# Mixture-of-experts block: y stores of the shared expert begun by ScalarE, down weights fetched two experts behind gate/up

## The chip, the cores and the metric

The kernel runs on one core of a Trainium2 chip. The metric is the device time of one execution in microseconds, and a change is judged by the median of several runs. The engines are PE (TensorE), ACT (ScalarE), DVE (VectorE), POOL (GpSimd) and SP (SyncE); SP computes nothing here and only begins DMAs and waits.

## The reference, cut to what matters

The program is a two-layer diffusion backbone block on 1024 latent tokens and 256 context tokens of width 1024. Each layer has a mixer and then a mixture of experts. Layer 0 sends all 1280 tokens through it, layer 1 only the 1024 latent ones. Both parts of the change lie in the mixture of experts:

```python
def swiglu(x, w1, w3, w2):
    return (jax.nn.silu(x @ w1) * (x @ w3)) @ w2

def moe(xf, router_w, router_b, w1, w3, w2, sw1, sw3, sw2):
    scores = jax.nn.sigmoid((xf @ router_w).astype(jnp.float32))
    _, idx = lax.top_k(scores + router_b.astype(jnp.float32), TOP_K)
    g = jnp.take_along_axis(scores, idx, axis=-1)
    g = g / (jnp.sum(g, axis=-1, keepdims=True) + 1e-20) * ROUTED_SCALE
    return routed_experts(xf, idx, g.astype(xf.dtype), w1, w3, w2) + swiglu(xf, sw1, sw3, sw2)
```

Six of 64 experts are taken per token (`TOP_K`), each with gate and up weights of 1024 x 256 and down weights of 256 x 1024 in float32, 1 MB each. A shared expert of the same shape sees every token. `routed_experts` sorts the (token, expert) pairs by expert and adds each expert's gated result to its tokens.

## The kernel before

Everything is float32. The program is a row of stages (Setup, Modulation, NormIn and so on); every engine runs its part of a stage, and all five meet at its end (L117, L2096). Two stages matter here, and each occurs once per layer.

**Route** (n = 10 tiles of 128 tokens in layer 0, 8 in layer 1). DVE works out the six experts of each token, counts per expert, and the place of every pair in a table; it then raises `placed`. POOL waits for `placed` and scatters each tile's pairs to `slot_table` in DRAM, n x 6 indirect DMAs of 128 rows of 8 bytes (L1464). Meanwhile PE and ACT compute the shared expert tile by tile. For tile t PE does the gate and up product (L1684), ACT takes its SiLU and a copy (L1537, L1538), POOL or DVE multiplies the two (L1446; POOL for tiles 0 to 2, DVE from 3 on, behind `placed`), PE transposes (L1478), ACT copies the result out (`h_out`, L1523), PE does the down product (L1697), and ACT copies y to one of two buffers in `bc` (`y_out`, L1529). In ACT's program the order within a round t is h_out(t-1), SiLU and copy of t, y_out(t-1). SP stores each y tile to DRAM (L1424); from tile 2 on the y copy waits until the store of two tiles earlier has landed (`ys`). PE's transposes and down product of a tile stand, in PE's program, around the gate/up product of the next one.

SP is in one queue: after the store of tile 3 it waits for `placed`, writes four columns of 128 int32 to `block_expert` in DRAM (L1428, one 4-byte element per partition), reads them back as registers (L1431), and loads the weights of the first `EARLY` = 4 experts (L1730 gate and up, L1734 down). Only then do the stores of tiles 4 and up follow.

**Experts.** Pairs are cut into units of 64 tokens of one expert, and two units make a block of 128 rows; 75 blocks in layer 0, 64 in layer 1. The experts' weights stand in a ring of five slots of 3 MB. The order within a block b is: POOL gathers rows for block b+3 (L1835) and adds block b-1's result to y (L1844), DVE transposes the rows (L1965), PE does gate/up of b (L1871, L1872, one for each of the two units) and then down of b-1. PE's first unit reads the ring; for the second unit ACT copies the weights to a held place, gate/up with `hold` (L1942, two copies) and down with `hold_down` (L1934). ACT's order in a block is h_out(b-1) (L1928), hold_down(b-1), SiLU of b (L1952), hold(b+1); both copies wait for the DMA of the weights.

SP refills the ring in a fixed order, with the experts numbered by rank. The gate/up load of rank r (2 MB) goes to the slot of rank r-5 and waits until that one's last gate/up product is done; the down load (1 MB) likewise waits for its slot's last down product. Behind each gate/up load comes the down load of a lower rank:

```python
        def refill(rank, slot):
            refill_gate_up(rank, slot)
            refill_down(rank - DOWN_LAG, (slot - DOWN_LAG) % RING)
```

`DOWN_LAG` is 3.

Of the kernel before, what the change touches and what calls it, by code (L numbers as in the profile page):

```python
# [6 lines left out]
F32, BF16, I32, U32 = mybir.dt.float32, mybir.dt.bfloat16, mybir.dt.int32, mybir.dt.uint32  # L7
# [5 lines left out]
P = 128  # L13
D = 1024
# [15 lines left out]
BANK = 512  # L30
# [20 lines left out]
SHARED_AT = 2 * SLOT  # L51
FIRST_SLOT = 3
EARLY = 4
DOWN_LAG = 3


class Machine:
# [75 lines left out]
def bcast(row, parts=P):  # L133

    return row.partition_broadcast(parts)
# [7 lines left out]
class Stage:  # L143
# [12 lines left out]
    def sync(self, sp):  # L156
        pass
# [4 lines left out]
    def act(self, act):  # L162
        pass
# [1219 lines left out]
class Route(Stage):  # L1383
# [30 lines left out]
    def sync(self, sp):  # L1414
        m, io, L, n = self.m, self.m.io, self.layer, self.n
        sp.dma_start(self.gt(self.BIAS, NE), bcast(io["router_b"][L])).then_inc(self.bias, 16)
        sp.wait_ge(self.default_made, 1)
        sp.dma_start(self.table_rows(), m.slots[:, :, :].rearrange("p b c -> p (b c)")).then_inc(self.default_stored, 16)
        for slot in range(RING):
            sp.sem_inc(self.experts.w_gu[slot])  # L1420
            sp.sem_inc(self.experts.w_down[slot])
        for t in range(n):
            sp.wait_ge(self.y_sb, t + 1)
            sp.dma_start(m.y[L][t * P:(t + 1) * P, :], m.bc[:, (t % 2) * D:(t % 2 + 1) * D]).then_inc(self.ys[t % 2], 16)  # L1424
            if t == 3:
                sp.wait_ge(self.placed, 1)
                for c in range(4):
                    sp.dma_start(m.block_expert[c:c + 1, :].rearrange("o b -> b o"),  # L1428
                                 self.gt(self.UNITS_I + c, 1).bitcast(I32)).then_inc(self.expert_out, 16)
                sp.wait_ge(self.expert_out, 64)  # L1430
                sp.dma_start(m.regs[0:1, 0:4 * P], m.block_expert.rearrange("c b -> (c b)").unsqueeze(0)).then_inc(self.regs_in, 16)  # L1431
                sp.wait_ge(self.regs_in, 16)
                for r in range(EARLY):
                    expert = self.experts.expert(sp, r)
                    self.experts.load_gate_up(sp, expert, r)
                    self.experts.load_down(sp, expert, r)
        sp.wait_ge(self.scattered, 16 * n * TOPK)
        sp.dma_start(m.slots[:, :, :].rearrange("p b c -> p (b c)"), self.table_rows()).then_inc(self.table, 16)
        for i in range(2):
            sp.wait_ge(self.ys[i], 8 * n)  # L1440
        sp.wait_ge(self.table, 16)
# [72 lines left out]
    def act(self, act):  # L1514
        m, a, n = self.m, self.nc.scalar, self.n
        a.activation(m.mx[:, self.SIG:self.SIG + n * NE], m.logits[:, 0:n, :].rearrange("p t e -> p (t e)"),
                     ACT.Sigmoid).then_inc(self.sig, 1)

        def h_out(t):
            act.wait_ge(self.h_t, t + 1)  # L1520
            if t:
                act.wait_ge(self.down, t)
            a.copy(m.st[:, D + 768:D + 1024], m.bank(2, 256)).then_inc(self.ht_sb, 1)  # L1523

        def y_out(t):
            act.wait_ge(self.down, t + 1)
            if t >= 2:
                act.wait_ge(self.ys[t % 2], 16 * (t // 2))
            a.copy(m.bc[:, (t % 2) * D:(t % 2 + 1) * D], m.ps[:, 3 * BANK:5 * BANK]).then_inc(self.y_sb, 1)  # L1529

        for t in range(n):
            if t:
                h_out(t - 1)
            act.wait_ge(self.gate_up, t + 1)
            if t:
                act.wait_ge(self.h_made, t)
            a.activation(m.st[:, D:D + 256], m.bank(t % 2)[:, 0:256], ACT.Silu).then_inc(self.silu_done, 1)  # L1537
            a.copy(m.st[:, D + 256:D + 512], m.bank(t % 2)[:, 256:512]).then_inc(self.silu_done, 1)  # L1538
            if t:
                y_out(t - 1)  # L1540
        h_out(n - 1)
        y_out(n - 1)
# [159 lines left out]
class Experts(Stage):  # L1702
# [72 lines left out]
    def sync(self, sp):  # L1775
# [5 lines left out]
        def refill_gate_up(rank, slot):  # L1781
            passes = last_pass(rank)
            expert = self.expert(sp, rank)
            sp.wait_ge(self.gate_up, passes)
            self.load_gate_up(sp, expert, slot)

        def refill_down(rank, slot):
            passes = last_pass(rank)
            expert = self.expert(sp, rank)
            sp.wait_ge(self.down, passes + 1)  # L1790
            self.load_down(sp, expert, slot)
# [5 lines that stand above are left out]
        sp.wait_ge(self.xl[0], 64)  # L1797
        for r in range(EARLY, RING):
            expert = self.expert(sp, r)
            self.load_gate_up(sp, expert, r)  # L1800
            self.load_down(sp, expert, r)
        for r in range(RING, RING + DOWN_LAG):
            refill_gate_up(r, r % RING)
        for r in range(RING + DOWN_LAG, 2 * RING):
            refill(r, r % RING)
# [3 lines left out]
        for r in range(NE // RING * RING, NE):  # L1809
            refill(r, r % RING)  # L1810
        for r in range(NE - DOWN_LAG, NE):
            refill_down(r, r % RING)
# [358 lines left out]
```

## Time and profile before

| | |
|---|---|
| runs | 3388.67, 3396.74, 3397.57 us; median 3396.74 |
| the profiled execution | 3391.56 us, of which the span of its records is 3389.8 |
| mean granted TensorE clock | 0.923 |
| busy share of the span | PE 84%, ACT 34%, DVE 32%, POOL 29% |
| moved by DMA | 710 MB, 209 GB/s in the mean |

The profile is of one execution. Its times are in microseconds from the start of the span. A busy share is a mean over stages with different limits. PE's ends are modelled, and what a group of instructions waited for is inferred from semaphore events; where the profile saw no local releaser it says "remote" or "issue".

### The profile page before, as it was taken

The page shows a single profiled execution, that of the slowest core. Times are in us where ns is not written, and L with a number is a line of the kernel's source. Part 1 is how long each engine was busy: PE and PEld are TensorE (multiplying, and loading weights), DVE is VectorE, ACT ScalarE, POOL GpSimd, SP SyncE. Part 2 cuts the span into 40 slices and gives each one's busy share as a digit, 9 for nine tenths or more (in the row PEclk, how much of TensorE's full clock was granted, in tenths as well). Part 3 has the DMA queues.
Part 4 walks back from the last instruction along what each step waited for, and adds up shares of the span by engine and source line. Part 5 has one row for each costly group of instructions (what it writes and reads, how often), then busy time and mean ns, then how long its engine had stood idle before and what let it go on. Part 6 is the DMA issues. An engine that isn't in the chain of part 4 may idle for free. (4 is left out here: it accounts for less than half of the span.)

```text
span 3389.8 us, 43944 instructions
## 1 busy us (share of the span) xinstructions
PE 2847.7 (84%) x12303; PEld 1230.4 (36%) x12304; DVE 1100.2 (32%) x1615; ACT 1150.5 (34%) x1310; POOL 995.4 (29%) x936
## 2 busy tenths in 40 slices
PE   4799769985799999889947998759867999999991
PEld 0345434432233333233314544325522333333330
DVE  0311203340333333223325634533412333333334
ACT  0211001111455555445531103541103555555550
POOL 0000000033455445445520000000053545445453
PEclk7899889997899999999978999989888999999995
DMA  7430156514698997998667100024145899999975
GB/s 310 161 130 0 58 188 236 199 37 164 235 316 271 328 322 221 339 360 303 190 201 265 36 0 1 1 59 162 59 138 206 287 331 360 368 355 361 361 247 214
DMA packets 150030, 710.08 MB, mean 209 GB/s; under 512 B 37998, under 2 KB 39306, under 8 KB 95428
## 3 DMA queue, kind: packets, MB, share of 16 engines
q1 hardware_dynamic: 94612, 569.37, 42.9%
q0 software_dynamic: 55344, 139.78, 16.5%
q8 instruction: 39, 0.64, 0.1%
q14 instruction: 35, 0.29, 0.0%
HBM read 623.08 MB, written 121.52 MB: 220 GB/s over the span
## 5 line engine op out<-in xcount | busy, mean ns | idle before, releaser
L1871 PE MATMUL ps<-arena,bc 128*64 x2224 | 984.6, 596 | 48.3 <-DVE bc L1965 20.5
L1872 PE MATMUL ps<-ht,bc 128*64 128x512 f32 x2224 | 984.9, 596 | 0.0
L1835 POOL DMA_INDIRECT bc<-h,kv x580 | 585.6, 1010 | 287.6 <-issue 184.0
L1871 PE MATMUL ps<-arena,st 128*64 x1112 | 525.5, 617 | 63.9 <-issue 56.0
L1942 ACT COPY ht<-arena 128x2048 f32 x282 | 521.8, 1897 | 156.1 <-issue 133.7
L1872 PE MATMUL ps<-ht,st 128*64 128x512 f32 x1112 | 525.5, 617 | 0.0
L1871 PEld LDWEIGHTS ps<-arena,bc 128*64 128x64 f32 x2224 | 295.2, 137 | 609.1 <-issue 605.2
L1934 ACT COPY ht<-arena 128x2048 f32 x139 | 264.2, 1900 | 122.3 <-DMA arena<-exp_w_down 109.2
L1871 PEld LDWEIGHTS ps<-arena,st 128*64 128x64 f32 x1112 | 157.1, 142 | 397.4 <-issue 397.4
L909 PE MATMUL ps<-arena 128*128 128x512 f32 x576 | 254.4, 600 | 50.8 <-DMA arena<-router_w 50.8
L1965 DVE STREAM_TRANSPOSE bc<-bc 128x1024 f32<-128x1024 f32 x141 | 289.9, 2056 | 18.8 <-DMA bc<-h,kv 18.8
L1872 PEld LDWEIGHTS ps<-ht,bc 128*64 128x64 f32 x2224 | 295.1, 137 | 0.0
L2005 DVE TENSOR_TENSOR st<-st,ps 128x256 f32<-128x256 f32 x139 | 58.5, 421 | 627.8 <-ACT st L1952 542.0
L1952 ACT ACTIVATE st<-ps 128x256 f32<-128x256 f32 x139 | 53.2, 383 | 459.3 <-PE ps L1872 418.7
L1844 POOL DMA_INDIRECT y<-gt,kv x70 | 113.5, 1621 | 318.3 <-issue 179.6
L1844 POOL DMA_INDIRECT y<-st,kv x69 | 111.9, 1621 | 323.0 <-issue 160.3
L909 PEld LDWEIGHTS ps<-arena 128*128 128x128 f32 x576 | 109.7, 193 | 185.1 <-issue 185.1
L447 PE MATMUL ps<-arena,ht 128*128 128x512 f32 (+1 forms) x448 | 167.3, 531 | 10.8 <-DMA arena<-od_w_in 5.8
L982 PE MATMUL ps<-ht,arena 128*128 128x512 f32 x384 | 165.1, 592 | 1.9 <-SPq L117 1.9
L1984 DVE TENSOR_SCALAR gt<-ps,slots 128x1024 f32<-128x1024 f32 x70 | 89.9, 1284 | 212.1 <-PE ps L1872 195.7
L1872 PEld LDWEIGHTS ps<-ht,st 128*64 128x64 f32 x1112 | 157.1, 142 | 0.0
L1984 DVE TENSOR_SCALAR st<-ps,slots 128x1024 f32<-128x1024 f32 x69 | 88.6, 1284 | 207.3 <-PE ps L1872 185.1
(251 smaller groups left out, 2805.0 us busy)
## 6 DMA issues: line engine op xcount, KB each, us to landing
arena<-exp_w_gate SPq DMA_DIRECT2D x128, 1024.0 KB
arena<-exp_w_up SPq DMA_DIRECT2D x128, 1024.0 KB
arena<-exp_w_down SPq DMA_DIRECT2D x128, 1024.0 KB
arena<-ada_w SPq DMA_DIRECT2D x8, 3072.0 KB
arena<-ada_w POOLq DMA_DIRECT2D x24, 1024.0 KB, 8.8
arena<-y SPq DMA_DIRECT2D x36, 512.0 KB, 7.7
xres<-st SPq DMA_DIRECT2D x28, 512.0 KB, 3.9
y<-gt SPq DMA_DIRECT2D x20, 512.0 KB, 5.6
```

Source lines behind the costliest of these rows:

```text
L447: last = te.matmul(m.bank(self.row_bank(u, i), n), m.ht[:, k * TOK + u * P:k * TOK + (u + 1) * P], self.weights()[:, k, c0:c0 + n], start= ...
L909: last = te.matmul(m.bank(2 * (t % 2) + h), m.mx[:, k * TOK + t * P:k * TOK + (t + 1) * P], wout[:, k, h * BANK:(h + 1) * BANK], start=(k ...
L982: last = te.matmul(m.bank(n % 8), w[:, k, col:col + P], m.ht[:, k * TOK + half * BANK:k * TOK + (half + 1) * BANK], start=(k == 0), stop=( ...
L1835: g.indirect_dma_start(out=self.rows(parity)[:, c * 256:(c + 1) * 256], out_offset=None, in_=h2, in_offset=bass.IndirectOffsetOnAxis(ap=m. ...
L1844: g.indirect_dma_start(out=m.y[self.layer], out_offset=bass.IndirectOffsetOnAxis(ap=m.index[:, at:at + 1], axis=0), in_=self.y_tile(tile), ...
L1871: te.matmul(out[0:UNIT], lhs[:, 0:UNIT], first, start=start, stop=stop)
L1872: return te.matmul(out[UNIT:P], lhs[:, UNIT:P], second, start=start, stop=stop)
L1934: a.copy(self.held_down(), m.arena[:, ds(self.at(rank) + 2 * KT * DE, 2 * D)]).then_inc(self.held_d, 1)
L1942: a.copy(held[:, k], ring[:, k]).then_inc(self.held_gu, 1)
L1965: v.transpose(self.rows_t(parity).rearrange("p (k c j) -> p c k j", k=KT, c=4), self.rows(parity).rearrange("p (c i k) -> p c k i", c=4, k ...
L1984: v.tensor_scalar(self.y_tile(tile), m.ps[:, 4 * BANK:6 * BANK], self.gate(b), None, ALU.mult).then_inc(self.y_d, 1)
L2005: v.tensor_tensor(m.st[:, D + 256:D + 512], m.st[:, D:D + 256], m.bank(0)[:, 256:512], ALU.mult).then_inc(self.h_made, 1)
```

## The change

Three things: `DOWN_LAG` is 2; SP's part of Route no longer stores y and waits for `placed` right after its first two DMAs; ACT begins the store of a y tile behind its copy, after waiting for that copy's own end.

```diff
-DOWN_LAG = 3
+DOWN_LAG = 2
...
-        for t in range(n):
-            sp.wait_ge(self.y_sb, t + 1)
-            sp.dma_start(m.y[L][t * P:(t + 1) * P, :], m.bc[:, (t % 2) * D:(t % 2 + 1) * D]).then_inc(self.ys[t % 2], 16)
-            if t == 3:
-                sp.wait_ge(self.placed, 1)
-                for c in range(4):
-                    sp.dma_start(m.block_expert[c:c + 1, :].rearrange("o b -> b o"),
-                                 self.gt(self.UNITS_I + c, 1).bitcast(I32)).then_inc(self.expert_out, 16)
-                sp.wait_ge(self.expert_out, 64)
-                sp.dma_start(m.regs[0:1, 0:4 * P], m.block_expert.rearrange("c b -> (c b)").unsqueeze(0)).then_inc(self.regs_in, 16)
-                sp.wait_ge(self.regs_in, 16)
-                for r in range(EARLY):
...
+        sp.wait_ge(self.placed, 1)
+        for c in range(4):
+            sp.dma_start(m.block_expert[c:c + 1, :].rearrange("o b -> b o"),
+                         self.gt(self.UNITS_I + c, 1).bitcast(I32)).then_inc(self.expert_out, 16)
+        sp.wait_ge(self.expert_out, 64)
+        sp.dma_start(m.regs[0:1, 0:4 * P], m.block_expert.rearrange("c b -> (c b)").unsqueeze(0)).then_inc(self.regs_in, 16)
+        sp.wait_ge(self.regs_in, 16)
+        for r in range(EARLY):
...
-            a.copy(m.bc[:, (t % 2) * D:(t % 2 + 1) * D], m.ps[:, 3 * BANK:5 * BANK]).then_inc(self.y_sb, 1)
+            y = m.bc[:, (t % 2) * D:(t % 2 + 1) * D]
+            a.copy(y, m.ps[:, 3 * BANK:5 * BANK]).then_inc(self.y_sb, 1)
+            act.wait_ge(self.y_sb, t + 1)
+            act.dma_start(m.y[self.layer][t * P:(t + 1) * P, :], y).then_inc(self.ys[t % 2], 16)
```

SP's queue in Route of layer 0, before (each row is a line of the kernel, what it does and how often in a row; `kv` holds the registers, `gt` the routing tables):

```order
69 L1416 DMA gt<-router_b 128x64
70 L1418 DMA slot_table<-slots 128x192
71 L1424 DMA y<-bc 128x1024 x4
72 L1428 DMA block_expert<-gt 128x1 x4
73 L1431 DMA kv<-block_expert 1x512
```

and the same place now:

```order
69 L1416 DMA gt<-router_b 128x64
70 L1418 DMA slot_table<-slots 128x192
71 L1424 DMA block_expert<-gt 128x1 x4
72 L1427 DMA kv<-block_expert 1x512
73 L1741 TENSOR_LOAD kv
```

The four y stores ahead of `block_expert` are gone, as are the six behind the early weights.

ACT's queue in Route, one round of a tile, now:

```order
117 L1536 ACTIVATE st<-ps 128x256
118 L1537 COPY st<-ps 128x256
119 L1526 COPY bc<-ps 128x1024
120 L1528 DMA y<-bc 128x1024
121 L1519 COPY st<-ps 128x256
```

The store stands between the y copy of tile t-1 and the copy of the transposed product of tile t; before, that copy followed directly.

SP's queue at the start of Experts, ranks 6 and 7 before (L1730 is gate/up, L1734 down, L1779 and L1742 read the registers):

```order
126 L1730 DMA arena<-exp_w_gate 128x2048
127 L1730 DMA arena<-exp_w_up 128x2048
...
133 L1730 DMA arena<-exp_w_gate 128x2048
134 L1730 DMA arena<-exp_w_up 128x2048
...
141 L1734 DMA arena<-exp_w_down 128x2048
```

and the same place now:

```order
124 L1729 DMA arena<-exp_w_gate 128x2048
125 L1729 DMA arena<-exp_w_up 128x2048
...
132 L1733 DMA arena<-exp_w_down 128x2048
...
138 L1729 DMA arena<-exp_w_gate 128x2048
139 L1729 DMA arena<-exp_w_up 128x2048
...
146 L1733 DMA arena<-exp_w_down 128x2048
```

The first down refill (rank 5) comes behind the gate/up of rank 7 now, and behind that of rank 8 before; so on for every rank.

## Rows read from the trace of the kernel before

**Rows 1.** Page, costliest groups: busy us, mean ns, idle time before it and its releaser.

```profile
L1934 ACT COPY ht<-arena 128x2048 f32 x139 | 264.2, 1900 | 122.3 <-DMA arena<-exp_w_down 109.2
```

**Rows 2.** Stretches: length, busy time by engine, granted clock, DMA share, GB/s.

```profile
682.00:859.00 177.00, 119.04 (x325) 53.31 (x325) 40.57 (x92) 23.12 (x44) 65.09 (x67) 0.83 0.29 103
859.00:1746.00 887.00, 828.10 (x4200) 301.52 (x4200) 294.41 (x331) 468.30 (x377) 435.52 (x386) 0.97 0.84 283
2432.00:2568.00 136.00, 93.12 (x252) 41.83 (x252) 33.78 (x82) 18.87 (x36) 50.20 (x55) 0.85 0.35 126
2568.00:3322.00 754.00, 704.32 (x3580) 257.84 (x3582) 250.73 (x288) 401.86 (x322) 372.28 (x331) 0.96 0.91 317
744.00:812.00 68.00, 25.93 (x49) 10.61 (x48) 0.42 (x1) 2.68 (x6) 45.53 (x48) 0.69 0.57 199
...
3242.00:3256.00 14.00, 6.13 (x26) 2.21 (x28) 0.60 (x2) 5.76 (x4) 5.64 (x5) 0.63 1.02 400
2900.00:3100.00 200.00, 187.55 (x956) 68.38 (x954) 64.53 (x68) 105.58 (x85) 94.92 (x84) 0.97 1.00 364
```

**Rows 3.** PE's timeline, Route of layer 0: gate/up, then the down product of the tile before.

```profile
743.39 7.03 PE L1684 MATMUL ps<-arena,ht 128*128 128x512 f32 x16
...
750.26 3.60 PE L1697 MATMUL ps<-arena,st 128*128 128x512 f32 x8
```

**Rows 4.** ACT's timeline, Route of layer 0.

```profile
762.95 0.38 ACT L1537 ACTIVATE st<-ps 128x256 f32<-128x256 f32 x1 [18.30 <-remote]
...
785.34 1.01 ACT L1529 COPY bc<-ps 128x1024 f32<-128x1024 f32 x1 [21.75 <-remote]
...
812.02 0.38 ACT L1537 ACTIVATE st<-ps 128x256 f32<-128x256 f32 x1 [20.71 <-remote]
```

**Rows 5.** SP's timeline, Route of layer 0 (a merged row spans its first to last).

```profile
744.76 2.23 SPq L1428 DMA_DIRECT2D block_expert<-gt  x4
...
809.79 43.60 SPq L1424 DMA_DIRECT2D y<-bc  x6
```

**Rows 6.** POOL's timeline: first and last scatter of layer 0, then of layer 1.

```profile
727.77 1.09 POOL L1464 DMA_INDIRECT slot_table<-gt  x1 [5.90 <-DVE gt L1635]
...
802.89 0.96 POOL L1464 DMA_INDIRECT slot_table<-gt  x1 [0.30 <-issue]
...
2471.27 1.03 POOL L1464 DMA_INDIRECT slot_table<-gt  x1 [4.98 <-DVE gt L1635]
...
2531.09 0.96 POOL L1464 DMA_INDIRECT slot_table<-gt  x1 [0.30 <-issue]
```

**Rows 7.** ACT's and SP's timelines, Route of layer 1.

```profile
2519.05 0.38 ACT L1537 ACTIVATE st<-ps 128x256 f32<-128x256 f32 x1 [29.33 <-remote]
...
2538.65 1.01 ACT L1529 COPY bc<-ps 128x1024 f32<-128x1024 f32 x1 [18.95 <-remote]
...
2489.83 2.25 SPq L1428 DMA_DIRECT2D block_expert<-gt  x4
```

**Rows 8.** ACT's and PE's timelines, Experts: first and last of ten long down waits.

```profile
1121.38 1.90 ACT L1934 COPY ht<-arena 128x2048 f32 x1 [6.88 <-DMA arena<-exp_w_down]
...
3230.96 0.38 ACT L1952 ACTIVATE st<-ps 128x256 f32<-128x256 f32 x1 [1.12 <-PE ps L1872]
...
3247.70 1.90 ACT L1934 COPY ht<-arena 128x2048 f32 x1 [11.36 <-DMA arena<-exp_w_down]
3249.50 0.38 ACT L1952 ACTIVATE st<-ps 128x256 f32<-128x256 f32 x1
...
3262.99 0.38 ACT L1952 ACTIVATE st<-ps 128x256 f32<-128x256 f32 x1 [3.48 <-PE ps L1872]
...
3249.87 1.11 PE L1871 MATMUL ps<-arena,st 128*64 x1 [8.21 <-issue]
```

**Rows 9.** ACT's timeline, Experts of layer 0: two SiLUs one block apart.

```profile
1693.95 0.38 ACT L1952 ACTIVATE st<-ps 128x256 f32<-128x256 f32 x1 [3.49 <-PE ps L1872]
...
1704.77 0.38 ACT L1952 ACTIVATE st<-ps 128x256 f32<-128x256 f32 x1 [3.56 <-PE ps L1872]
```

More of the change, by code:

```diff
@@ L1421, in sync @@
             sp.sem_inc(self.experts.w_down[slot])
-        for t in range(n):
-            sp.wait_ge(self.y_sb, t + 1)
-            sp.dma_start(m.y[L][t * P:(t + 1) * P, :], m.bc[:, (t % 2) * D:(t % 2 + 1) * D]).then_inc(self.ys[t % 2], 16)
-            if t == 3:
-                sp.wait_ge(self.placed, 1)
-                for c in range(4):
-                    sp.dma_start(m.block_expert[c:c + 1, :].rearrange("o b -> b o"),
-                                 self.gt(self.UNITS_I + c, 1).bitcast(I32)).then_inc(self.expert_out, 16)
-                sp.wait_ge(self.expert_out, 64)
-                sp.dma_start(m.regs[0:1, 0:4 * P], m.block_expert.rearrange("c b -> (c b)").unsqueeze(0)).then_inc(self.regs_in, 16)
-                sp.wait_ge(self.regs_in, 16)
-                for r in range(EARLY):
-                    expert = self.experts.expert(sp, r)
-                    self.experts.load_gate_up(sp, expert, r)
-                    self.experts.load_down(sp, expert, r)
+        sp.wait_ge(self.placed, 1)
[6 more added lines that the diff above has]
+        for r in range(EARLY):
+            expert = self.experts.expert(sp, r)
+            self.experts.load_gate_up(sp, expert, r)
+            self.experts.load_down(sp, expert, r)
         sp.wait_ge(self.scattered, 16 * n * TOPK)
```

## The prediction

> **What bounds the kernel now.** I first read the page's costliest groups for waits that end on something the diff touches. There is one: ScalarE's copy of the down weights (L1934) sits idle 122.3 us, 109.2 of it for the DMA of exp_w_down [rows 1]. Then the table by stretch [rows 2]: routing plus shared expert takes 177 us in layer 0 and 136 in layer 1 with the DMA engines at 0.29 and 0.35; the expert stages take 887 and 754 us with PE busy 828 and 704 and the DMA engines at 0.84 and 0.91. So the experts are bound by PE with holes of 50 to 60 us in each stage, and from 2900 to 3100 the transfers are full as well (1.00, 364 GB/s). Last, the timeline of each engine in the two places that the change edits.
>
> *Routing, layer 0.* PE hands a tile over in 7.03 + 3.60 us of matmuls [rows 3]. From 744 to 812 this breaks down: ScalarE's SiLUs come at 762.95 and 812.02 and the y copy between them at 785.34, after 18.3 to 21.8 us of idleness each, put down to "remote" [rows 4], and PE is busy 25.93 us of those 68 [rows 2]. The reader should check whether a y store is what is missing. It is not: the SiLU at 762.95 waits for PE's gate/up and DVE's product alone, and those matmuls began at 743.39 [rows 3]. SyncE drags too: its four tiny block_expert stores begin at 744.76, and the y stores of tiles 4 and up only at 809.79, with just twelve loads issued between [rows 5]. GpSimd scatters slot_table all that time, steadily every 1.27 us, 60 times from 727.77 to 802.89 in layer 0, 48 times from 2471.27 to 2531.09 in layer 1 [rows 6]. Layer 1 repeats the pattern: block_expert at 2489.83, next SiLU only at 2519.05, y copy at 2538.65 [rows 7]. In both layers the drag begins within a few us of block_expert and ends 7 to 9 us after the last scatter begins. Why PE's finished work is seen so late I can't read from the trace; its two ends I can.
>
> *Experts.* At 3247.70 the down copy waited 11.36 us for its DMA, and PE then stood idle 8.21 us [rows 8]. There are ten such waits of over 6 us, the first at 1121.38; I added them to 88.6 us of the 109.2.
>
> **The change, part by part.**
>
> *Down weights one expert earlier.* Nothing is added: 128 loads of 1 MB as before. What moves is SyncE's order: the down load of an expert now stands behind the gate/up of the second expert after it, not the third. So 2 MB fewer lie ahead of it: at 364 GB/s [rows 2] 2.10 MB/364 = 5.8 us, and it is also issued at an earlier release, up to one block (10.8 us, from the SiLUs at 1693.95 and 1704.77 [rows 9]) sooner. The cap of the gain: PE hides 11.36 - 8.21 = 3.15 us of a wait, so ten waits cost 88.6 - 31.5 = 57 us of idle PE. Around such a hole the clock also falls: 0.63 granted between 3242 and 3256 [rows 2], and the SiLUs at 3230.96, 3249.50 and 3262.99 are 32.0 us apart where two blocks of 10.8 take 21.5: 10.5 us lost, 8.2 in the hole and 2.3 behind it [rows 8]. Ten times 2.3 is 23, the cap 80 us. Taking 5.8 us off each wait leaves holes of some 2.5 us on two waits and under 1 on three, 7 us in all: 73 us gained at best. But part comes back, since no byte is saved. Where transfers are full, an earlier down load pushes the next gate/up back by 1 MB, 2.9 us, and at experts with a single half block two of them pass per block. I split the cap by layer as the ten fall, 45 and 35 us: in layer 0, where the DMA share of 0.84 leaves room, I take three quarters, 33 us; in layer 1 (0.91, with the full stretch) half, 17. **Gain 50 us**, bounds 20 and 73. SyncE's own waits for a slot's last down product may grow, but the queue behind them holds the next gate/up load, whose release is a block away.
>
> *block_expert and the early loads no longer behind y of tile 3.* SyncE now waits for "placed" alone, which released GpSimd's first scatter at 727.77 and 2471.27 [rows 6]. block_expert used to start at 744.76 and 2489.83 [rows 5, 7], so it comes 17.0 and 18.6 us earlier. The early loads that follow ended by 809 us, 50 us ahead of the first expert block, so their earliness buys nothing: no one waits. If the drag starts with these tiny stores, as its first end suggests, it grows by 17.0 and 18.6 us, while GpSimd's last scatter holds its other end in place. Within it the shared expert gets about one tile done in 68 us (0.15 of a tile per 10.6 us) and outside one in 10.6 [rows 3]; so 17.0 x 0.85 = 14.4 us, and in layer 1 (one tile in 50 us) 18.6 x 0.79 = 14.7. **Cost 29 us**. Bounds: 0 if the drag doesn't care for SyncE, 36 if nothing gets done within it.
>
> *y stores on ScalarE.* Eighteen stores move, ten and eight. SyncE took 0.3 to 0.6 us for one (four block_expert issues in 2.23 us [rows 5]). On ScalarE each stands between the y copy and the next tile's transposed copy, which PE needs only behind 7.03 us of gate/up matmuls [rows 3]: hidden, except at the last tile, where h_out follows it directly. The wait for its own copy and the issue: 1 us per layer, **2 us**, bounds 0 and 12 (2.8 us apiece, SyncE's pace within the drag, for four stores). No ScalarE copy waited for a store that SyncE held back: the copy of tile 6, the first that could, comes after 812.02 and behind PE.
>
> The sum, against the profiled execution's 3391.6 us (span 3389.8; the median of the runs, 3396.7, is 0.15% above): 3391.6 - 50 + 29 + 2 = **3373 us**.
>
> **The rivals.**
>
> 1. *The drag belongs to GpSimd's scatters alone* and sets in after some sixteen of them, wherever block_expert stands. For it: block_expert follows the first scatter by nearly the same time in both layers (17.0 and 18.6 us), so the traces cannot part the two. Against it: y stores and scatters ran side by side from 728 to 744 with no drag. Then 3391.6 - 50 + 2 = 3344 us. The Trainium skill's "DMA: Bandwidth & Descriptors", Issuing engines are not separate DMA queues, says that starting DMAs from several engines saves only the sequencer's time to begin them; by it the queue half of this change would be worth about nothing, which is this case, and rows 4 and 5 don't contradict it.
>
> 2. *Slower: the down wait turns into a gate/up wait.* If transfers, not their order, bind at the ten places, then what the down copy no longer waits for, the next gate/up copy does, and PE idles just as long. For it: the DMA share is 1.00 between 2900 and 3100, in which two of the ten waits fall, and 1.02 around the 11.36 us wait [rows 2]. Against it: 0.84 over layer 0, where six of the ten lie. It decides once less than 31 us of the 80 are kept; with 10 kept and the full 29 + 2 paid, 3391.6 - 10 + 31 = 3413 us.
>
> 3. *ScalarE's "remote" waits are the store queue after all* and go away. The three in layer 0 sum to 60.8 us [rows 4], the two in layer 1 to 48.3 [rows 7]; PE's 7.03 us per gate/up and 3.60 per down product [rows 3] would be waited for anyway, 17.7 and 10.6, which leaves some 80 us. 3391.6 - 50 - 80 = 3262 us. Against it stands the SiLU at 762.95, which no store holds.
>
> **How the numbers follow.** Forecast 0.50, rival 1 0.30, rival 2 0.12, rival 3 0.08. The forecast's own range, from its bounds less the extremes, is 3353 to 3395. The range 3335 to 3395 takes in that and rival 1 with 9 us below it; outside lie rivals 2 and 3. About 0.3%, 10 us, is what a measurement of this kernel can tell from no change; against the median that means below 3387 for faster. The forecast is faster if over 36 us are kept, which I give 0.85; with rivals 1 and 3 that makes 0.79. Within 0.3%: the rest of the forecast and a mild form of rival 2, 0.13. Slower 0.08.
>
> **What would show it.** Right: the down copy's wait for exp_w_down falls from 109 us to under 40, with perhaps some waits for exp_w_up of over 2 us in their place; the expert stages shorten by some 33 and 17 us. In routing, block_expert is issued at about 728 on the old clock, the first "remote" wait of ScalarE comes one and a half tiles earlier than before, and the stage grows from 177 to some 192 us and from 136 to some 152. Wrong: routing of unchanged length (rival 1) or down by 50 us (rival 3); or gate/up waits as long as the down waits were (rival 2).

## The result and the profile after

The changed kernel takes 3341.55 us (median of 8 runs, 3336.52 to 3352.72) against 3396.84 for the kernel before (8 runs, 3388.67 to 3399.3). The ratio is 0.9845, with a 95% interval of 0.983 to 0.986: 55 us faster. The forecast was 24 us. The direction was right and the time lies inside the range, but it moved more than twice as far, to within 3 us of rival 1 (3344 us).

The profiled execution took 3336.24 us, its span is 3334.4 (3389.8 before), the mean granted clock 0.926 (0.923). The same stretches as in [rows 2], shifted to where they now lie; the columns are length, busy time by engine (PE, PEld, DVE, ACT, POOL), granted clock, DMA share, GB/s:

```profile
679.00:856.00 177.00, 118.20 (x326) 53.10 (x325) 41.06 (x95) 24.14 (x45) 64.26 (x67) 0.83 0.30 103
856.00:1712.00 856.00, 819.85 (x4200) 300.95 (x4200) 293.04 (x328) 469.69 (x377) 435.48 (x386) 0.98 0.86 294
2400.00:2535.00 135.00, 92.12 (x252) 41.38 (x252) 34.26 (x85) 19.57 (x37) 50.16 (x55) 0.85 0.36 127
2535.00:3265.00 730.00, 696.86 (x3576) 256.32 (x3578) 251.28 (x285) 402.86 (x322) 372.27 (x331) 0.98 0.93 328
```

Route is as long as it was: 177 us in layer 0, 135 against 136 in layer 1. Experts is shorter by 31 us (887 to 856) and 24 us (754 to 730), and PE's holes in it (length less PE busy) are 36 and 33 us, where they were 59 and 50. The rest of the gain, 8 us in each layer, is PE's own busy time, which shrank at a higher granted clock (0.98, where it was 0.97 and 0.96). The stretches were cut by eye. For a finer measure I bound each stage by two instructions of ACT: Route from its sigmoid to its first hold copy, Experts from there to its last held copy of down weights. All stage times below are of this kind, each from the one profiled execution of its kernel, in us:

| kernel | Route 0 | Experts 0 | Route 1 | Experts 1 |
|---|---|---|---|---|
| before | 174.6 | 877.6 | 134.6 | 746.8 |
| after | 174.1 | 847.3 | 133.3 | 724.9 |
| difference | -0.6 | -30.4 | -1.3 | -21.9 |

The differences were taken before rounding and sum to 54.2 of the 55.4 us that the span lost. The copies of held weights, from the page of the kernel after (busy, mean ns, idle before and its releaser):

```profile
L1941 ACT COPY ht<-arena 128x2048 f32 x282 | 521.8, 1897 | 162.9 <-issue 115.3
...
L1933 ACT COPY ht<-arena 128x2048 f32 x139 | 264.2, 1901 | 59.7 <-DMA arena<-exp_w_down 42.4
```

The idleness for exp_w_down fell from 109.2 us [rows 1] to 42.4. It did not turn into an equal wait for gate/up. The view of waits (us in total, times, longest) has, first before and then after:

```profile
ACT ht L1942 <- DMA arena<-exp_w_up: 22.3, 20, 1.4
```

```profile
ACT ht L1941 <- DMA arena<-exp_w_up: 47.6, 43, 2.4
```

Twenty-three more waits, of about 1 us each, and none over 2.4 us. Three down waits of over 6 us remain where there were ten (9.43, 8.26 and 6.55 us); two of them are, on ACT's timeline:

```profile
1390.57 1.90 ACT L1933 COPY ht<-arena 128x2048 f32 x1 [9.43 <-DMA arena<-exp_w_down]
...
2983.24 1.90 ACT L1933 COPY ht<-arena 128x2048 f32 x1 [8.26 <-DMA arena<-exp_w_down]
```

Now Route of layer 0. SP's timeline has block_expert where the prediction put it, released by `placed`: it goes out at 725.17, just ahead of the first scatter at 726.02:

```profile
725.17 1.75 SPq L1424 DMA_DIRECT2D block_expert<-gt  x4
```

ACT's timeline of the same stage (L1536 is the SiLU, L1526 the y copy, L1528 the store that moved, L1519 the copy of the transposed product):

```profile
738.18 0.38 ACT L1536 ACTIVATE st<-ps 128x256 f32<-128x256 f32 x1 [5.26 <-PE ps L1683]
...
742.65 0.33 ACTq L1528 DMA_DIRECT2D y<-bc  x1
743.07 0.37 ACT L1519 COPY st<-ps 128x256 f32<-128x256 f32 x1 [0.45 <-ACT bc L1526]
776.58 0.38 ACT L1536 ACTIVATE st<-ps 128x256 f32<-128x256 f32 x1 [33.13 <-remote]
...
798.28 1.01 ACT L1526 COPY bc<-ps 128x1024 f32<-128x1024 f32 x1 [21.05 <-remote]
...
810.28 0.38 ACT L1536 ACTIVATE st<-ps 128x256 f32<-128x256 f32 x1 [5.32 <-remote]
```

The reader should see three things. A y store leaves ACT idle for 0.45 us between two copies, 0.33 us of it to begin the store. SiLUs otherwise come 10.53 us apart, so one was due at about 748.7, and nothing was late up to 743.07, though block_expert had been out for 18 us. And the end of the drag still goes with the last scatter: it is over by 810.28, 9 us after that scatter begins at 801.15.

Who is late to whom shows beside it, on the timelines of PE and DVE (L1683 is the gate/up product, L1442 the product of its two halves, L1474 the transposes):

```profile
741.64 7.03 PE L1683 MATMUL ps<-arena,ht 128*128 128x512 f32 x16
748.51 3.60 PE L1696 MATMUL ps<-arena,st 128*128 128x512 f32 x8
777.83 0.67 PE L1474 MATMUL ps<-ident,st 128*128 128x128 f32 x2 [25.73 <-ACT st L1537]
```

```profile
777.25 0.43 DVE L1442 TENSOR_TENSOR st<-st 128x256 f32<-128x256 f32 x1 [37.93 <-ACT st L1537]
```

After the late SiLU, DVE goes on as soon as ACT's copy of 776.86 ends at 777.22, and PE right behind DVE. Of these steps only the one from PE to ACT is late: PE's gate/up product ends at 748.67 by the profile, and its successor on PE begins at 748.51, but ACT's SiLU begins at 776.58. The trace's list of semaphore updates, which the views give only as "remote", has PE's update for this product at 776.55, 27.9 us behind the product's end; outside the drag the two are 0.01 us apart. The same list puts the down product's update 46.2 us behind its end (798.25 after 752.10), and that of the transposes 26.1 us. PE's ends are modelled, so whether PE finished late or only told of it late isn't shown.

### The profile page after: what moved, and what is told of

Same layout as the page of the kernel before. It is cut to its first block and busy times, and to the rows that moved or that the text cites. A ratio compares the mean times of both kernels' runs of the same rounds, so it can differ in the third digit from the quotient of the medians.

```text
span 3334.4 us, 43904 instructions
## 1 busy us (share of the span) xinstructions
PE 2834.1 (85%) x12303; PEld 1228.9 (37%) x12304; DVE 1101.1 (33%) x1615; ACT 1154.4 (35%) x1310; POOL 994.4 (30%) x936
## 5 line engine op out<-in xcount | busy, mean ns | idle before, releaser
L1870 PE MATMUL ps<-arena,st 128*64 x1112 | 510.7, 603 | 23.5 <-issue 15.9
L1871 PE MATMUL ps<-ht,st 128*64 128x512 f32 x1112 | 510.7, 603 | 0.0
L1933 ACT COPY ht<-arena 128x2048 f32 x139 | 264.2, 1901 | 59.7 <-DMA arena<-exp_w_down 42.4
```

The costliest lines, as they stand in the source:

```text
L1870: te.matmul(out[0:UNIT], lhs[:, 0:UNIT], first, start=start, stop=stop)
L1871: return te.matmul(out[UNIT:P], lhs[:, UNIT:P], second, start=start, stop=stop)
L1933: a.copy(self.held_down(), m.arena[:, ds(self.at(rank) + 2 * KT * DE, 2 * D)]).then_inc(self.held_d, 1)
```

## The experiments

"Route" and "Experts" are the stage times as above. Ratios are against the kernel before on the same chip, with 95% intervals.

### The two halves apart

`e1_lag_only`, of the kernel before:

```diff
-DOWN_LAG = 3
+DOWN_LAG = 2
```

> The kernel before with DOWN_LAG 2 and nothing else; SyncE still stores y. Theory (the lag alone carries the gain; the drag in routing belongs to GpSimd's scatters): 3341 to 3346 us, the expert stages shorter by about 30 and 22 us, routing of unchanged length. Rival (the moved stores carry part of it): over 3355 us. The forecast on record, where the moved stores cost 29 us: under 3320 us.

Measured: 3347.19 us, ratio 0.9866 (0.9851 to 0.9881), -46 us; that is 1 us above the range of the theory and far from both others. Experts 851.4 and 724.5: 26.2 and 22.3 us shorter. Route 176.1 and 138.2, 1.5 and 3.6 us longer, which I did not follow up. `e3_lag_1` below has nearly the same (176.1 and 137.7) with nothing edited in Route, so differences of this size between two single executions prove nothing.

`e2_stores_only`, the kernel after with the lag put back:

```diff
-DOWN_LAG = 2
+DOWN_LAG = 3
```

> The changed kernel with DOWN_LAG back at 3: only the y stores on ScalarE and the earlier block_expert. Theory (drag by the scatters alone): 3394 to 3399 us, no difference from before. The forecast on record: 3420 to 3430 us. Rival (the store queue had held ScalarE): under 3380 us.

Measured: 3388.79 us, ratio 0.9983 (0.9974 to 0.9992), -5 us, which lies between the ranges of the theory and of its rival. Route 174.7 and 133.4, as before the change (174.6 and 134.6), with block_expert 17 and 19 us earlier. That refutes the term of +29 us: the drag does not grow when block_expert moves. The two ratios multiply to 0.9849, the measured 0.9845, so the halves add up and the lag is nearly all of it.

This is also what the Trainium skill ("DMA: Bandwidth & Descriptors", Issuing engines are not separate DMA queues) says of such a move, that it saves only the sequencer's time to begin the transfers. The measurement agrees: with eighteen stores moved, and block_expert with them, the time fell by 5 us.

`e3_lag_1`, the kernel after:

```diff
-DOWN_LAG = 2
+DOWN_LAG = 1
```

> The changed kernel with DOWN_LAG 1. Theory (order matters by the 2 MB ahead of a down load, and three down waits of 6 to 9 us are left in the changed kernel): up to 10 us faster than it, 3330 to 3341 us, with some gate/up waits in place of down waits. Rival (gate/up becomes the late one as soon as down is early): equal or slower than the changed kernel, 3341 to 3360 us.

Measured: 3339.76 us, ratio 0.9841 (0.9828 to 0.9855): no different from lag 2, so the theory's gain is not shown, although the time lies in its range. Experts 845.9 and 725.9 (847.3 and 724.9). Its view of waits:

```profile
ACT ht L1941 <- DMA arena<-exp_w_up: 61.0, 45, 12.6
...
ACT ht L1933 <- DMA arena<-exp_w_down: 7.2, 9, 1.1
```

The down waits are gone, 42.4 to 7.2 us, and a gate/up wait of 12.6 us has come, where the longest had been 2.4. The waits for exp_w_up add up to 61.0 us, where they were 47.6. At lag 1 a part of the wait does turn into the other: rival 2's mechanism exists, one step further on.

### What the drag depends on

`e4_scatter_by_4`, the kernel after; POOL lets every four scatters land before it goes on:

```diff
         for i in range(n * TOPK):
+            if i and i % 4 == 0:
+                pool.wait_ge(self.scattered, 16 * i)
             g.indirect_dma_start(out=m.slot_table, out_offset=bass.IndirectOffsetOnAxis(
```

> The changed kernel, but GpSimd waits before every fourth scatter of slot_table until all earlier ones have landed, so that four take about 7 us and not 5. Theory A (the drag comes from the rate of the scatters, more than something can take in): no drag, ScalarE's copies stay 10.5 us apart, GpSimd ends at about 830 on the clock of the changed kernel instead of 803, routing of layer 0 shorter by 15 to 25 us and of layer 1 by 10 to 20: 3300 to 3315 us. Theory B (it comes from their number or their being there at all): the drag starts as before or a little later and lasts until the later last scatter, routing longer by some 20 us per layer: 3365 to 3385 us.

Measured: 3335.82 us, ratio 0.9833 (0.9819 to 0.9846). That is in neither range: theory A has the mechanism right and the time 21 us too low. The drag is gone altogether: the six SiLUs from 739.67 to 792.32 come 10.53 us apart. But the scatters now end at 836.95 in place of 801.15, and Experts can't begin without the table. POOL idles 4.5 to 6.3 us at each of the first five breaks and 1.4 us at each of the other nine. Route is 162.6 in layer 0, 11.5 us shorter, and in layer 1 138.8, 5.5 longer.

`e5_quiet_sync`, the kernel after; SP begins nothing until all scatters have landed:

```diff
         sp.wait_ge(self.placed, 1)
+        sp.wait_ge(self.scattered, 16 * n * TOPK)
         for c in range(4):
...
-        sp.wait_ge(self.scattered, 16 * n * TOPK)
```

> The changed kernel, but SyncE begins block_expert and the four early loads only when all scatters have landed, so that during the scatters it issues nothing at all. Theory A (the drag is made by the scatters alone): ScalarE's SiLUs stop being 10.5 us apart at the same place, about 20 us behind the first scatter, and go on only about 8 us behind the last; the early loads then end at about 850 on the clock and the experts start 0 to 20 us late. Rival (SyncE's small stores or the weight loads are needed for it): SiLUs 10.5 us apart throughout, the last one at about 790 instead of 840.

Measured, one execution: 3374.96 us. The drag is there as before, with no DMA of SP in flight. ACT's timeline:

```profile
744.44 0.37 ACT L1519 COPY st<-ps 128x256 f32<-128x256 f32 x1 [0.45 <-issue]
761.31 0.38 ACT L1536 ACTIVATE st<-ps 128x256 f32<-128x256 f32 x1 [16.50 <-issue]
...
782.31 1.01 ACT L1526 COPY bc<-ps 128x1024 f32<-128x1024 f32 x1 [20.35 <-remote]
...
811.78 0.38 ACT L1536 ACTIVATE st<-ps 128x256 f32<-128x256 f32 x1 [22.80 <-remote]
...
822.52 0.38 ACT L1536 ACTIVATE st<-ps 128x256 f32<-128x256 f32 x1 [8.35 <-PE ps L1683]
```

The scatters ran from 727.39 to 802.53 and block_expert went out at 804.70. So neither SP's tiny stores nor its weight loads are needed for the drag; they suffer from it. SP's loads for four experts, spread over some 40 us of Route in the kernel after (740.77 to 781.44), took 8 us once the scatters had ended. The y stores that ACT begins are not needed either: in the kernel before, SP began none of them between 744 and 809 us [rows 5], and the drag lasted all that time. The 33 us that this execution lies above the kernel after are the price of the late loads: Route of layer 1 takes 154.7 us (133.3) and Experts of layer 0 854.3 (847.3).

`e6_pause_at_12`, the kernel after; POOL pauses once, after twelve scatters, until the SiLU of tile 5:

```diff
+            if i == 12:
+                pool.wait_ge(self.silu_done, 2 * 6)
```

> The changed kernel, but GpSimd pauses once behind its twelfth scatter of each layer, until the SiLU of tile 5 is through (some 10 us), then goes on at full pace. Theory A1 (the drag comes when scatters follow each other at full pace for some 20 us): it starts about 20 us behind the restart, so one tile to two tiles later than in the changed kernel. Theory A2 (it comes with the sixteenth scatter in all): it starts 5 us behind the restart.

Measured, one execution: 3334.65 us. POOL's timeline has the first scatter after the pause, and ACT's the SiLUs about it:

```profile
752.32 1.02 POOL L1462 DMA_INDIRECT slot_table<-gt  x1 [8.51 <-ACT st L1539]
```

```profile
761.92 0.38 ACT L1538 ACTIVATE st<-ps 128x256 f32<-128x256 f32 x1 [5.26 <-issue]
...
766.82 0.37 ACT L1521 COPY st<-ps 128x256 f32<-128x256 f32 x1 [0.45 <-issue]
779.96 0.38 ACT L1538 ACTIVATE st<-ps 128x256 f32<-128x256 f32 x1 [12.77 <-remote]
```

The pause puts the drag off. Everything is on time until 766.82, 14.5 us after the restart, and the SiLU due at 772.4, 20 us after it, comes at 779.96. A drag tied to the time since `placed`, or to the sum of scatters done, would have been back within 8 us of the restart; the SiLU of 761.92, 9.6 us after it, is on time.

### Breaks of other lengths

The same two lines as in e4 with another number.

`e7_scatter_by_8`, the kernel after, `i % 8`:

> The changed kernel, with GpSimd's wait for all earlier scatters before every eighth. By the by-4 kernel, where one wait cost 2.3 us, the scatters then end at about 818 and 2506 on its clock, 19 us earlier than there. Theory A1 (a short break lets something drain): no drag, routing some 28 us shorter than in the changed kernel in layer 0 and 14 in layer 1, 3295 to 3308 us. Rival (what counts is the mean pace, 1.56 us a scatter being still too fast): drag in part, 3315 to 3340 us.

`e8_scatter_by_12`, the kernel after, `i % 12`:

> The same with a wait before every twelfth scatter, 15 us in a row. Theory A1: no drag and 3290 to 3305 us. Rival (mean pace): the drag is back for most of its length, 3325 to 3345 us.

`e10_scatter_by_20`, the kernel after, `i % 20`:

> The changed kernel with the wait before every twentieth scatter, 25 us at full pace. Theory (the drag sets in after some 17 to 20 us at full pace): it comes at the end of each run of twenty and is gone after each break, SiLUs late by a few us each time; 3300 to 3325 us, between the by-12 form and the changed kernel. Rival (any break at all is enough): like by 12, 3288 to 3298 us.

| kernel | us | ratio (95%) | Route 0 | Route 1 | scatters of layer 0 end at |
|---|---|---|---|---|---|
| after | 3341.55 | 0.9845 (0.983 to 0.986) | 174.1 | 133.3 | 801.15 |
| by 4 | 3335.82 | 0.9833 (0.9819 to 0.9846) | 162.6 | 138.8 | 836.95 |
| by 8 | 3298.78 | 0.9717 (0.9699 to 0.9734) | 142.9 | 122.8 | 817.18 |
| by 12 | 3292.33 | 0.9706 (0.969 to 0.9722) | 141.3 | 115.0 | 814.70 |
| by 20 | 3310.00 | 0.9752 (0.9727 to 0.9777) | 156.5 | 114.0 | 808.80 |

The forms by 8, by 12 and by 20 all lie in the range of their theory. By 8 and by 12 differ by less than their intervals. By 12, ACT's timeline of Route of layer 0 is even up to the last SiLU, at 791.45; the y copy and the copy of the transposed product that follow are late:

```profile
738.74 0.38 ACT L1538 ACTIVATE st<-ps 128x256 f32<-128x256 f32 x1 [5.26 <-issue]
...
770.33 0.38 ACT L1538 ACTIVATE st<-ps 128x256 f32<-128x256 f32 x1 [5.26 <-PE ps L1685]
...
799.23 1.01 ACT L1528 COPY bc<-ps 128x1024 f32<-128x1024 f32 x1 [7.13 <-remote]
...
802.06 0.37 ACT L1521 COPY st<-ps 128x256 f32<-128x256 f32 x1 [1.82 <-remote]
```

So a remnant of the drag is there, by PE's updates 4.4 and 7.0 us late. It costs nothing here, as the stage now waits for the scatters, which end at 814.70. By 4 and by 8, none of the updates that ended a wait is late. The gain shows on PE too: from 744 to 812 PE is busy for 56.60 us at a granted clock of 0.95, where it had 25.93 us at 0.69 [rows 2]:

```profile
744.00:812.00 68.00, 56.60 (x135) 25.32 (x133) 2.13 (x5) 11.19 (x22) 43.70 (x45) 0.95 0.57 226
```

By 20, the drag comes back within the runs of twenty. The first run starts at 728.05 and its last scatter at 752.40. POOL's timeline has the first scatter behind each of the two breaks:

```profile
757.89 0.97 POOL L1462 DMA_INDIRECT slot_table<-gt  x1 [4.52 <-DMA slot_table<-gt]
...
784.49 0.97 POOL L1462 DMA_INDIRECT slot_table<-gt  x1 [1.42 <-DMA slot_table<-gt]
```

and ACT's the SiLUs about them:

```profile
745.11 0.37 ACT L1521 COPY st<-ps 128x256 f32<-128x256 f32 x1 [0.45 <-ACT bc L1528]
756.47 0.39 ACT L1538 ACTIVATE st<-ps 128x256 f32<-128x256 f32 x1 [10.99 <-remote]
...
767.69 0.38 ACT L1538 ACTIVATE st<-ps 128x256 f32<-128x256 f32 x1 [8.83 <-PE ps L1685]
...
786.17 0.38 ACT L1538 ACTIVATE st<-ps 128x256 f32<-128x256 f32 x1 [13.21 <-remote]
...
814.39 0.38 ACT L1538 ACTIVATE st<-ps 128x256 f32<-128x256 f32 x1 [13.71 <-remote]
```

The SiLU due at 750.7 came 5.8 us late, as the run ended. Behind the first break, with 4.5 us of idleness, the next was on its beat again, and the one 18 us later was 8 us late. The second break, with 1.4 us, did not lift the drag: the SiLU of 814.39 comes 18.2 us behind the end of its product. So a break in which all scatters land is not enough by itself.

### The break with the other parts

`e9_before_by_12`, the kernel before with the break by 12:

> The kernel before (lag 3, SyncE stores y), with GpSimd's wait before every twelfth scatter. Theory (drag, lag and store queue are separate costs): 50 us under before, 3340 to 3350 us, 47 to 52 us above the by-12 form of the changed kernel, which is the worth of the lag and a few us of the stores. Rival (without the drag the store queue of SyncE shows, as ScalarE's copies of tiles 6 and up wait for stores behind the early loads): 3355 us or more, with y copies that wait for a store.

Measured: 3341.43 us, ratio 0.9856 (0.9837 to 0.9875), -50 us. Route is 140.5 and 119.6, Experts 874.6 and 742.9, within 4 us of the kernel before. So this one edit to the kernel before is worth nearly as much as the whole change was (55 us), in the stage whose length the change left as it was; it needs none of the change.

The waits of the rival are there all the same, and so is a remnant of the drag. On ACT's timeline, a y copy in layer 0 and a SiLU in layer 1:

```profile
793.07 1.01 ACT L1531 COPY bc<-ps 128x1024 f32<-128x1024 f32 x1 [20.30 <-DMA y<-bc]
...
2491.01 0.39 ACT L1539 ACTIVATE st<-ps 128x256 f32<-128x256 f32 x1 [17.29 <-remote]
```

With the drag shorter, ACT does wait for a store of SP, 20.30 us here and 5.64 us once in layer 1; in layer 0 SP begins these stores from 768.54 on, behind the twelve early weight loads. It costs no time in Route of layer 0, since that stage waits for its scatters, which end at 814.93. Moving the stores takes this wait away and gains next to nothing by it: Route of layer 0 is 141.3 us by 12 with them moved. The SiLU of layer 1 comes 16.3 us behind the end of its product; the two breaks before it had been of 1.4 us each. A break every twelve scatters is close to the edge.

`e11_by_12_lag_1`, e8 with `DOWN_LAG = 1`:

> The by-12 form with DOWN_LAG 1. Lag 1 gave no more than lag 2 in the changed kernel (3340 and 3342 us). Theory: the same here, 3288 to 3296 us. Rival (lag 1 is worth some us that the noise hid): 3280 to 3288 us.

Measured: 3284.2 us, ratio 0.968 (0.9664 to 0.9696), the fastest of all. Experts 847.4 and 723.3 against 849.3 and 726.1 of e8. The time lies in the rival's range, but its interval overlaps that of e8 (0.969 to 0.9722) at the edge, the two ran beside different runs of the kernel before, and without the break lag 1 was worth nothing (e3). Whether lag 1 brings the 8 us between the medians, part of them or nothing is open.

## Why the prediction went wrong

- **What bounds the kernel.** Right: the Experts stages got shorter mostly by holes of PE, 59 and 50 us down to 36 and 33 (40 us in all), and by 16 us of PE's busy time at a higher clock, the second part of the prediction's cap. Route, with the same work and the same drag, kept its length.
- **Down weights one expert earlier: gain 50 us.** Right. The stages give 52 us; e1 against before and the kernel after against e2 give 46 and 47 us of medians. The split by layer, 33 and 17, was off: 30 and 22. The wait for exp_w_down fell to 42 us (forecast: under 40), and the gate/up waits that appear instead are no longer than 2.4 us. The cut from the cap of 80 us for transfers that are full was the right size, in part by luck: its split rests on a DMA share of 0.84 in layer 0, which is a mean. Just ahead of each of the ten long waits, in the 16 to 18 us before, the share is 1.02 or 1.03 in both layers, so the transfers were full at all of them, and yet seven of the ten went. What helped there was the order of the loads. Three waits kept 24 us between them, where I had left holes of 2.5 us at most, and e3 shows where the next step of the same kind lands.
- **block_expert and the early loads earlier: cost 29 us.** This is the step that failed: "If the drag starts with these tiny stores, as its first end suggests, it grows by 17.0 and 18.6 us." It doesn't start with them. e2 moved them and Route stayed within 1.3 us; e5 took everything of SP out of the way and the drag stayed. The term is 0, its lower bound, and 3373 - 29 = 3344 us is the time measured within 3 us. That closeness is partly luck: the sum starts from the profiled execution, and counted as a gain the other terms give 48 us, where 55 were measured.
- **y stores on ACT: cost 2 us.** No cost can be measured: e2, with this and the moved block_expert together, is 5 us faster than before. Where those 5 us come from is not shown.
- **Rival 1, at 0.30,** is what happened: the drag needs nothing but GpSimd's scatters and sets in some time after they begin. What I held against it, that y stores and scatters ran side by side from 728 to 744 with no drag, is just what it foresees, since the drag needs a run of scatters first. e4 and e7, which break the scatters up and change nothing else, have no drag. Nor could the first end of the drag speak for block_expert: in the kernel before the first late event is the end of PE's gate/up product of 743.39, due at 750.42, 5.7 us after block_expert at 744.76 but also 22.7 us after the first scatter at 727.77. In the kernel after, block_expert is 18 us out and nothing is late; the first late product is due at about 748.7, again 22.7 us after the first scatter at 726.02. The weight between forecast and rival 1 was a mistake too, as two readings fitted the same rows equally well.
- **Rival 2** (the wait changes its name) had 10 us kept of the 80; 52 were. As one long wait it shows only at lag 1; at lag 2 the waits for exp_w_up grew by 25 us while those for exp_w_down fell by 67. **Rival 3** (the drag is the store queue) is refuted by the kernel after: the stores are off SP and the 33.13 us wait is "remote" as before. A long wait for a store appears only where the drag is shortened and SP stores y (e9).

## What to carry to other kernels

Before a cost is hung on an event because it stands close to the start of a stall, list what else began within some 25 us of it, and price each reading; where the rows can't part them, the likeliest is not worth 0.50. When a loop issues many small indirect DMAs from GpSimd without a break and ScalarE gets on late with TensorE's finished products, try letting the loop wait for its own transfers. Here every 8 or 12 of them was worth some 50 us, as much as the better order of prefetch; every 8 left no late update, every 12 a few. When several streams of loads share one queue and one of them is late, move it forward in the order, and try one place further as well, to see whether the wait is gone or has only passed to another stream.

## What the runs showed of the hardware

The drag itself. GpSimd issued scatters of 128 rows of 8 bytes, one every 1.27 us. In layer 0 of the kernels before and after, in e5 and in the first run of e10, everything is on time for 17 us after the first of them, and the product due 22.7 us after it is the first that is seen late. In layer 1 of before and after the two figures are 18 to 19 and 24 us. From then on ACT gets on late with what PE has finished: by the semaphore updates, gate/up products are 6 to 40 us late (5.8 us in e10, 40.1 us in e5) and down products up to 46 us, while DVE and PE follow ACT without delay. SP's issues are slow too. In these four kernels and in e6 it ends 6 to 9 us after the last scatter begins.

What lifts it is less simple. After the pause of e6 (8.5 us of idleness) and after the first break of e10 (4.5 us) everything is on time again for 15 us, and late at 20 us. Breaks of 1.4 us do less: the second one of e10 did not lift the drag, and with runs of twelve some updates were late behind such breaks, 11 us after the restart in e8 and e9. Yet with runs of eight or four, breaks of 1.4 us were enough and no update was late. This would fit a backlog that builds up at full pace and drains in the breaks, but no run shows one, nor what the scatters fill up or block. Whether rows longer than 8 bytes would do the same is not shown either; no scatter of another size was tried, and its pace was changed only by breaks.

The cost of a break was a surprise of its own. Over all kernels, POOL idled 2.3 to 6.7 us at a break that came close behind SP's `block_expert` or weight loads, and 1.4 or 1.5 us at the others. By 12 in layer 0, the four breaks took 5.65, 5.23, 1.41 and 1.41 us. From 760 to 770, ahead of the second, the DMA share was 1.02; from 784 to 800, ahead of the fourth, it was 0.10. So four breaks made the scatters of layer 0 end only 14 us later, while the stage got 33 us shorter.
